# Weights of a linear-attention mixer fetched during the feed-forward ahead of it, and seven slots for the sample states

## The edit

- A first-fit allocator over several free stretches (`Regions`) lays the GLA stage's buffers into parts of SBUF. `w_in_c` is now three tiles of 1024 columns and a small one for the gate's 16 columns, each with its own semaphore. The v columns lie over the feed-forward's norm buffers, q and k over one weight buffer of its, the gate's columns over part of another.
- POOL issues the load of v in feed-forward 0 at group NG-2, tile 2, and those of the gate, `wgu`, the small constants, q and k at group NG-1, tile 1, after the down-projections of group NG-2. The load of r and of `w_out_c` stays after the fence.
- The sample states have seven slots (`RS = 7`) in both mixers. In GLA they lie over buffers that are out of use by then, each with its own event to wait for; four of the loads are issued ahead of `pool_F` of the last prompt tile.
- `wq` of cross-attention 1 is loaded from within GLA's sample section, behind the first seven state loads, and no longer after the fence.
- In HGRN2, ACT's squares for the norm of tile t+2 come right after `act_La`, ahead of `act_h_f`, `act_h_q` and `act_r`.

```diff
@@ feed-forward, POOL
             if ti == 0 and g + 1 < NG:
                 pool_ffn_load(l, g + 1)
+            if l == 0 and (g, ti) == (NG - 2, 2):
+                pool_gla_load_v()
+            if l == 0 and (g, ti) == (NG - 1, 1):
+                pool_gla_load_qk()
...
-    RS = 4
+    RS = 7
...
+    def pool_Es_load(M, b):
+        if b >= RS:
+            pool.wait_ge(M.st_s[b % RS].at(b - RS))
+        else:
+            for ev in M.slot_free(b):
+                pool.wait_ge(ev)
+        pool(G.dma_start(out=M.sS32[b % RS][:], in_=M.st_in[b].rearrange("h p d -> p h d"))).then_inc(*M.ld_s[b % RS].dma(b))
+
+    def pool_Es(M, first):
         ti = g_last
-        pool.wait_ge(M.r_ps.at(ti, 2 * M.dvc - 1))
-        for b in range(RS):
-            load(b)
+        for b in range(first, RS):
+            pool_Es_load(M, b)
+        M.between()
         for b in range(NSEQ_S):
             if b >= 2:
                 pool.wait_ge(M.U_ps.at(ti, b - 2))
             pool.wait_ge(M.ktm_ok.at(ti))
+            pool.wait_ge(M.r_ps.at(ti, 2 * M.dvc - 1))
             pool(G.tensor_scalar(M.kx[b % 2][:], M.ktm[0][:NS], msel32[:, b:b + 1], None, ALU.mult)).then_inc(*M.kx_ok.done(b))
             if b >= 1 and b - 1 + RS < NSEQ_S:
-                load(b - 1 + RS)
+                pool_Es_load(M, b - 1 + RS)
...
@@ act_hgrn
             act_La(H, t, 0)
             act_La(H, t, 1)
+            if t + 2 <= g_last:
+                act_Na(H, t + 2)
             act_h_f(t + 1)
             act_h_q(t + 1)
             act_r(H, t)
             act_h_lg(t + 1)
             act_Lu(H, t, 0)
             act_decay(H, t + 1)
-            if t + 2 <= g_last:
-                act_Na(H, t + 2)
             act_Lu(H, t, 1)
...
-    C.w = ar("w_in_c", [P, KD, 3088], BF16)
+    w_at = [f_wup_at, f_sq_at, keep.at]
+    C.w = [nc.alloc_sbuf_tensor_at(f"s_w_in_c{i}", [P, KD, 1024], BF16, offset=a) for i, a in enumerate(w_at)]
...
+    mix_sample_buffers(C, w_at[:2], [ar.at[n] for n in ("c_sq16", "a_h1", "c_vtm1", "c_S16_0", "c_eb", "c_bt", "a_h0")])
...
+    def c_slot_free(b):
+
+        return [[ss_ok.at("c", g_last)], [C.r_ps.at(g_last - 1, 3)], [o_done(C, g_last - 1)], [o_done(C, g_last - 1)],
+                [C.qt_ok.at(g_last, 1), C.eb_ok.at(g_last, "l")], [C.kt_ok.at(g_last, 1)], [C.r_ps.at(g_last, 3)]][b]
...
+    def pool_gla_load_v():
+        pool.wait_ge(ss_ok.at("f", 0, NTF - 1))
+        pool.wait_ge(h_ok.at("f", 0, NTF - 1))
+        pool(G.dma_start(out=C.w[1][:], in_=w_c[:, :, 1024:2048])).then_inc(*C.ld_w[1].dma())
+
+    def pool_gla_load_qk():
+        pool.wait_ge(dn_ok.at(0, (NG - 1) * NTF - 1, KD - 1))
+        pool(G.dma_start(out=C.wgd[:], in_=w_c[:, :, 3072:3088])).then_inc(*C.ld_gd.dma("gd"))
+        G.dma_start(out=C.wgu[:], in_=I["gla_wgu"]).then_inc(*C.ld_gd.dma("all"))
+        G.dma_start(out=C.sm[:], in_=I["gla_small"]).then_inc(*C.ld_sm.dma())
+        G.dma_start(out=C.w[0][:], in_=w_c[:, :, 0:1024]).then_inc(*C.ld_w[0].dma())
 
     def pool_gla_load():
-        wv = I["w_in_c"].rearrange("k p n -> p k n")
-        for c0 in range(0, 3088, 772):
-            G.dma_start(out=C.w[:, :, c0:c0 + 772], in_=wv[:, :, c0:c0 + 772]).then_inc(*C.ld_w.dma(c0))
-        G.dma_start(out=C.wgu[:], in_=I["gla_wgu"]).then_inc(*C.ld_w.dma("all"))
+        G.dma_start(out=C.w[2][:], in_=w_c[:, :, 2048:3072]).then_inc(*C.ld_w[2].dma())
         G.dma_start(out=C.wout[:], in_=I["w_out_c"].rearrange("k p n -> p k n")).then_inc(*C.ld_wout.dma())
+
+    def pool_wq_early():
+        pool.wait_ge(C.r_ps.at(g_last, 3))
+        pool_x_wq(1)
+
+    C.between = pool_wq_early
...
     def pool_gla():
-        for t in range(g_last):
+        for t in range(g_last - 1):
             pool_F(C, t)
-        pool_Es(C)
+        for b in range(4):
+            pool_Es_load(C, b)
+        pool_F(C, g_last - 1)
+        pool_Es(C, 4)
         pool_F(C, g_last)
```

More of the change, by code:

```diff
@@ L206, in __call__, with __init__, take @@
             return t
+    class Regions:
+        def __init__(self, *spans):
+            self.free = [list(s) for s in spans]
+            self.at = {}
+        def take(self, size):
+            for span in self.free:
+                at = (span[0] + 31) // 32 * 32
+                if at + size <= span[1]:
+                    span[0] = at + size
+                    return at
+            raise ValueError(f"SBUF: no region holds {size} bytes")
+        def __call__(self, name, shape, dt):
+            at = self.at[name] = self.take(int(np.prod(shape[1:])) * (2 if dt == BF16 else 4))
+            return nc.alloc_sbuf_tensor_at("s_" + name, list(shape), dt, offset=at)
     fences = [0]
@@ L335, in emit @@
     f_yb = [ar(f"yb{i}", [P, GS, 512], BF16) for i in range(2)]
+    f_sq_at = (ar.at + 31) // 32 * 32
     f_sq = ar("f_sq16", [P, KD, 512], BF16)
@@ L995, in mix_buffers, with mix_sample_buffers @@
         M.kx = [ar(f"{M.nm}_kx{i}", [64, 4, 128], BF16) for i in range(2)] if dvc == 2 else None
[L997 to L1003, removed]
+    def mix_sample_buffers(M, at16, at32):
+        M.sS16 = [nc.alloc_sbuf_tensor_at(f"s_{M.nm}_sS16_{i}", [P, NSEQ_S // 2, 4, M.dv], BF16, offset=a) for i, a in enumerate(at16)]
+        M.sS32 = [nc.alloc_sbuf_tensor_at(f"s_{M.nm}_sS32_{i}", [P, 4, M.dv], F32, offset=a) for i, a in enumerate(at32)]
     def mix_signals(M, past):
@@ L1096, in pe_proj @@
         for k in range(KD):
-            i = pe(T.matmul(ps, M.w[:, k, c0:c0 + m], M.h(ti, k), start=(k == 0), stop=(k == KD - 1)))
+            i = pe(T.matmul(ps, M.wcol(k, c0, m), M.h(ti, k), start=(k == 0), stop=(k == KD - 1)))
         return i
@@ L1136, in pe_v @@
                 for k in range(KD):
-                    i = pe(T.matmul(ps[:CT, :512], M.h(ti, k)[:, CT * p:CT * p + CT], M.w[:, k, 1024 + 512 * cb:1024 + 512 * cb + 512],
+                    i = pe(T.matmul(ps[:CT, :512], M.h(ti, k)[:, CT * p:CT * p + CT], M.wcol(k, 1024 + 512 * cb, 512),
                                     start=(k == 0), stop=(k == KD - 1)))
@@ L1300, in pe_Es @@
                 for b in range(NSEQ_S):
-                    i = pe(T.matmul(banks[j][:, col + 4 * b:col + 4 * b + 4], M.sS16[:, b, hd, 128 * dc:128 * dc + 128],
+                    i = pe(T.matmul(banks[j][:, col + 4 * b:col + 4 * b + 4], M.sS16[b // 8][:, b % 8, hd, 128 * dc:128 * dc + 128],
                                     M.qt16[q][:, hd, 4 * b:4 * b + 4], start=False, stop=(b == NSEQ_S - 1)))
@@ L1328, in act_Es @@
             act.wait_ge(M.ld_s[b % RS].at(b))
-            act(A.copy(M.sS16[:, b], M.sS32[b % RS][:])).then_inc(*M.S16_ok.done("s", b))
-    def pool_Es(M):
-        ti = g_last
[L1334 to L1337, removed]
-        pool.wait_ge(M.r_ps.at(ti, 2 * M.dvc - 1))
-        for b in range(RS):
-            load(b)
+            for ev in M.s16_free(b):
+                act.wait_ge(ev)
+            act(A.copy(M.sS16[b // 8][:, b % 8], M.sS32[b % RS][:])).then_inc(*M.S16_ok.done("s", b))
+    def pool_Es_load(M, b):
[6 more added lines that the diff above has]
+    def pool_Es(M, first):
+        ti = g_last
+        for b in range(first, RS):
+            pool_Es_load(M, b)
+        M.between()
         for b in range(NSEQ_S):
@@ L1455, in emit @@
     mix_buffers(H, ar, 1, F32, 2)
-    mix_sample_buffers(H, a0_at)
+    mix_sample_buffers(H, [a0_at, a0_at + 8192], [a0_at + 16384 + 2048 * i for i in range(RS)])
+    H.kx = [nc.alloc_sbuf_tensor_at(f"s_h_kx{i}", [64, 4, 128], BF16, offset=a0_at + 16384 + 2048 * RS + 1024 * i) for i in range(2)]
+    if 16384 + 2048 * RS + 2048 > 32768:
+        raise ValueError("the sample states run into the output weights")
+    H.wcol = lambda k, c0, m: H.w[:, k, c0:c0 + m]
     mix_signals(H, None)
@@ L1464, in emit @@
     H.lb_ok = sg("h_lb", dve)
+    H.slot_free = lambda b: [H.r_ps.at(g_last, 1)]
+    H.s16_free = lambda b: []
+    H.between = lambda: None
     H.ld_v = lambda: H.ld_w[2].at()
@@ L1678, in pool_hgrn @@
         pool_F(H, g_last - 1)
-        pool_Es(H)
+        pool_Es(H, 0)
         pool_F(H, g_last)
-    ar = Arena(keep.at)
     C = Mix()
     C.nm, C.scale, C.norm, C.r0 = "c", -1.0 / 16.0, 1, 2048
-    C.w = ar("w_in_c", [P, KD, 3088], BF16)
[L1687 to L1691, removed]
+    w_at = [f_wup_at, f_sq_at, keep.at]
+    C.w = [nc.alloc_sbuf_tensor_at(f"s_w_in_c{i}", [P, KD, 1024], BF16, offset=a) for i, a in enumerate(w_at)]
+    C.wout = nc.alloc_sbuf_tensor_at("s_w_out_c", [P, KD, D], BF16, offset=keep.at + 16384)
+    early = Regions((f_wdn_at, f_wdn_at + 8192))
+    C.wgd = early("w_gd", [P, KD, 16], BF16)
+    C.wgu = early("wgu", [16, 512], BF16)
+    C.sm = early("gsm", [P, 6], F32)
+    C.gn = early("gnb", [P, 2], F32)
+    C.nb = early("gnegb", [P, 4], F32)
+    ar = Regions((early.free[0][0], f_wdn_at + 8192), (keep.at + 32768, f_wup_at), (f_wup_at + 16384, f_wdn_at),
+                 (f_wdn_at + 8192, f_sq_at), (f_sq_at + 16384, nc.sbuf_usable_end))
```

(34 more changed lines are left out.)

## The computation

```
for l in (0, 1):
    h = rms_norm(x, norm_mix[l])
    even:  x += W_out_ab [HGRN2(h) | S5+GLU(h)]
    odd:   x += W_out_c GLA(h)          # h @ w_in_c gives q 512 | k 512 | v 1024 | r 1024 | low-rank gate 16
    x += cross_attend(rms_norm(x), memory K, V)     # wq, wkv, wo
    x += conv_ffn(rms_norm(x))                      # up, causal conv of width 3, silu(a)*b, down
y = rms_norm(x)

# both HGRN2 and GLA are gated linear attention, 4 heads, in chunks of 64:
#   S_t = diag(exp(log_g_t)) S_{t-1} + k_t v_t^T,   o_t = S_t^T q_t
# HGRN2: state 128 x 128 per head; GLA: state 128 x 256 per head
# a sample sequence begins with a state from memory and leaves its new one there
```

## Where the time went without the edit

| | before |
|---|---|
| median of 3 runs | 2912.34 us (2906.26 to 2983.9) |
| profiled execution, device time | 2908.69 us |
| its span, slowest core | 2907.1 us |
| spans of the eight cores | 2876.3 to 2907.1 us |
| PE busy | 2145.6 us, 74% |
| DVE busy | 1857.8 us, 64% |
| ACT busy | 1371.1 us, 47% |
| POOL busy | 655.4 us, 23% |
| chain that ended last | PE 48%, DVE 24%, ACT 11%, issue 6%, DMA 6%, POOL 4% |

### Profiler output for the unedited kernel

The page is one execution under the profiler, slowest core; times in us unless marked ns, Lnnn a source line. Parts: engine busy times, 40 slices in busy tenths (PEclk is TensorE's granted clock), DMA queues, the critical chain, the costliest instruction groups (busy, mean ns, idle before and its releaser), DMA issues.

```text
span 2907.1 us, 39302 instructions; the slowest of 8 cores (2876.3 to 2907.1 us)
## 1 busy us (share of the span) xinstructions
PE 2145.6 (74%) x14868; PEld 1157.9 (40%) x14868; DVE 1857.8 (64%) x3274; ACT 1371.1 (47%) x2539; POOL 655.4 (23%) x1274
## 2 busy tenths in 40 slices
PE   4787214344679788999994799973479789999994
PEld 3565102221334334444441566652334334444441
DVE  2666475674433388988885466654233388988887
ACT  3767213214233375555552566651233376555555
POOL 1222543662011022222211001124111022212211
PEclk9899557567889899999997899985789899999997
DMA  9000410003496731133105300015696522022103
GB/s 197 1 1 5 116 37 4 1 5 51 77 148 86 108 44 22 23 44 44 23 1 79 49 1 1 1 56 184 106 148 95 98 44 44 2 43 44 23 1 130
DMA packets 143519, 159.01 MB, mean 55 GB/s; under 512 B 7760, under 2 KB 113888, under 8 KB 143328
## 3 DMA queue, kind: packets, MB, share of 16 engines
q0 software_dynamic: 100848, 113.83, 25.6%
q1 hardware_dynamic: 42480, 42.66, 4.8%
HBM read 229.68 MB, written 28.02 MB: 89 GB/s over the span
## 4 chain that ended last, share of the span: by engine, by line
PE 48%; DVE 24%; ACT 11%; issue 6%; DMA 6%; POOL 4%; POOLq 2%; SPq 0%; DVEq 0%; ACTq 0%
PE bank L437 12%; PE bank L1097 7%; PE bank L454 6%; DVE s_cc L533 4%; PE bank L789 4%; PE bank L942 3%; DVE s_cc L535 3%; PE bank L1429 3%; DVE s_x L553 3%; PE bank L303 2%; PE bank L1137 2%; DMA s_wgu<-gla_wgu 1%; POOLq L215 1%; DVE s_hall L311 1%; DVE s_x_h L311 1%
## 5 line engine op out<-in xcount | busy, mean ns | idle before, releaser
L437 PE MATMUL bank<-s_hall,s_wup 128*128 128x512 bf16 (+1 forms) x3520 | 673.7, 352 | 64.0 <-DVE s_x L553 50.2
L437 PEld LDWEIGHTS bank<-s_hall,s_wup 128*128 128x128 bf16 x3520 | 305.6, 100 | 426.4 <-DVE s_x L553 61.0
L502 ACT COPY s_ext<-bank 128x512 f32<-128x512 f32 (+1 forms) x440 | 222.9, 507 | 316.1 <-PE bank L437 315.9
L454 PE MATMUL bank<-s_yb,s_wdn 128*128 128x512 bf16 (+1 forms) x1760 | 335.9, 346 | 28.1 <-ACT s_cc L505 24.2
L533 DVE SCALAR_TENSOR_TENSOR s_cc<-s_ext,s_cw,s_cc 128x512 f32<-128x512 f32 (+1 forms) x440 | 287.3, 653 | 78.6 <-ACT s_cc L505 71.9
L505 ACT ACTIVATE s_cc<-bank,s_cb,s_cw 128x512 f32<-128x512 f32 (+1 forms) x440 | 312.9, 713 | 0.0
L535 DVE SCALAR_TENSOR_TENSOR s_cc<-s_ext,s_cw,s_cc 128x512 f32<-128x512 f32 (+1 forms) x440 | 289.7, 658 | 15.6
L414 POOL COPY s_tail<-s_ext 128x2 f32<-128x2 f32 x352 | 120.6, 343 | 750.5 <-ACT s_ext L502 749.7
L553 DVE TENSOR_TENSOR s_x<-s_x,bank 128x512 f32<-128x512 f32 (+1 forms) x480 | 246.9, 585 | 0.0
L454 PEld LDWEIGHTS bank<-s_yb,s_wdn 128*128 128x128 bf16 x1760 | 150.0, 99 | 205.3 <-ACT s_cc L505 35.1
L513 ACT ACTIVATE s_sa<-s_cc 128x512 f32<-128x512 f32 (+1 forms) x220 | 122.2, 555 | 121.7 <-DVE s_cc L535 121.6
(11 more groups left out here) (355 smaller groups left out, 3494.1 us busy)
## 6 DMA issues: line engine op xcount, KB each, us to landing
s_wup<-ffn_up POOLq DMA_DIRECT2D x20, 1024.0 KB, 12.4
s_x_kt<-kTc POOLq DMA_DIRECT2D x32, 512.0 KB, 10.4
s_x_vt<-vc POOLq DMA_DIRECT2D x32, 512.0 KB, 8.5
s_wdn<-ffn_dn POOLq DMA_DIRECT2D x10, 1024.0 KB, 19.4
s_x<-xT SPq DMA_DIRECT2D x8, 1024.0 KB, 26.9
s_wkv<-wkv POOLq DMA_DIRECT2D x8, 1024.0 KB, 29.7
s_c_sS<-st_gla POOLq DMA_DIRECT2D x16, 512.0 KB, 4.9
gla_s<-s_c_sS SPq DMA_DIRECT2D x16, 512.0 KB, 3.6
```

What stands on the lines that cost most here:

```text
L437: i = pe(T.matmul(ps[:, :n], f_wup[r][:, k, half, 128 * j:128 * j + 128], f_hall[:, k, s0:s0 + n], start=(k == 0), stop=(k == KD - 1)))
L454: i = pe(T.matmul(ps[:, :n], f_wdn[r][:, j, 128 * oc:128 * oc + 128], f_yb[si % 2][:, j, :n], start=(j == 0), stop=(j == gs - 1)))
L502: act(A.copy(ev[:, :, 2:L + 2], pv)).then_inc(*ext_ok.done(l, si, j, half))
```

## Measured

Change in run time: -1.6%.

The kernel got 1.6% faster: the ratio of its time to the time before is 0.984 with a 95% interval of 0.982 to 0.986. The execution profiled took 2865.83 us against 2908.69 us before, 42.9 us less; the forecast was 89 us less. Medians over all runs of a kernel don't compare here, since in some runs one half of the chip ran at a lower clock; the ratios leave those out.

A forecast was written before the change was run, and what follows sets the result against it. The prediction saw waits between fences or in series on PE (weights, state slots, wq, norm) as the bound, so gains add: 39 + 20 + 10 + 10 + 10 = 89 us, 2912 - 89 = 2823 us, between 2792 and 2856.

The forecast's parts named there:

- the ring stops limiting: GLA's sample section: seven slots and four early loads end POOL's 35.4 us loss to stores, leaving DMA; gain 20 us.
- about 81: GLA's sample section: the length before, in us, from which 62 us of transfers was subtracted for a 20 us gain.
- gain of 20 us: GLA's sample section: 53.5 us of transfers, less four of 32, plus 16 us for wq, makes 62 us against about 81.
- "10 us" for cross-attention 1: Start of cross-attention 1: after the fence PE no longer waits 10.7 us for wq; gain 10 us.
- I expect 10 us of the idle 20 back: HGRN2's sample section: same ring of slots, POOL busy 39.8 of 60 us and its work stays; gain 10 us.
- PE waits 34.1 us for it: HGRN2: moving the norm's square ahead of the gates on ACT shortens PE's wait, other ACT work comes later; gain 10 us.
- The weights fetched under the feed-forward: Start of GLA: q, k, v and gate weights fetched early end a 39.5 us wait for DMA; gain 39 us.
- The other side: Moved norm costs 10 us and wq takes the sample section's gain: 49 us gained, 2863 us; within 2%, chance 0.11.

The follow-up runs named there:

- the six kernels: The kernel before, the changed kernel (0.984), and the changed kernel with four slots (0.986), wq behind the fence (0.989), loads two turns later (0.975), or both last edits (0.975).

## Looking back

### Why the prediction was wrong

**The main cause.** The forecast was 89 us, and the kernel gained 43 us. Half of what is missing (22.8 of 46 us) lies in GLA's sample section, forecast 20 us shorter and measured 2.8 us longer (95.2 against 92.4 us). The step that failed is "With seven slots and four loads issued early the ring stops limiting". It read POOL's 35.4 us of waiting for stores, which the slots were to remove, as the ring running out of slots. What set the wait was the place of the load in POOL's program. In turn b POOL issues the load that waits for the store of state b-1 and only then makes the next mask, so PE, DVE, the store and the next mask but one form a loop, at four slots as at seven. With seven slots POOL lost 35.0 us. Going back to four slots cost only 3.6 us. With seven slots kept and the loads moved two turns later, so that they wait for the store of state b-3, the section fell from 95.2 to 78.5 us, and the kernel before was beaten by 2.5% (interval 2.0 to 2.9%) in place of 1.6%; its profiled execution, 2838.42 us, lies inside the range that was forecast.

The sum of that term fails in a second place. It took the section to be as long as its transfers, 62 us, and subtracted that from "about 81" us, a figure that none of its rows gives: the window read was 85 us, and the section took 92.4 us. The 62 us were right as DMA time. The slowest core's DMA engines were busy for 0.64 of the 95 us from 1909 us on, 60.8 us, in the changed kernel, and for 0.79 of 78.5 us, 62.0 us, with the later loads. But DMA time was not what the section's length followed.

That POOL stalls whole behind a wait is seen in the trace: it was idle 3.91 us ahead of a load at 1957.86, and the mask that PE waited 5.32 us for followed it. The Trainium skill, page "PSUM — Partial Sum Buffer", section "Engine vs sequencer instructions", says that the queues of ScalarE, VectorE and GpSimdE are strict FIFO; the page "DMA: Bandwidth & Descriptors", section "Anatomy of one DMA — SWDGE (gpsimd) path", says that DMA engines do not wait on semaphores, the issuing sequencer does so before dispatch. By these rules a load with an unmet wait blocks the masks behind it, and the trace agrees.

**wq in the sample section.** wq, the query weights of cross-attention 1, was moved from behind the fence into this section. The "gain of 20 us" had its transfer in it as 16 us of DMA time that would fill up idle DMA, and "10 us" for cross-attention 1 beside it. Measured by putting its load back behind the fence, wq costs the section 8.6 us (86.6 us without it). What it gives cross-attention 1 is less certain, 7.3 us with the loads as changed and 2.9 us with the loads two turns later; cores of one kernel differ by 5 to 10 us in that stage. The forecast counted its gain full and its price only within a sum of DMA time, which was not the limit. Its price comes by latency: the longest wait of POOL for a store is 15.1 us, where it was 5.4 us before and 5.5 us with seven slots and wq behind the fence. Cross-attention 1 gained 4.1 us against before, not 10, though PE's 10.7 us wait for wq went. Over the six kernels the three with wq early took 252.7 to 255.0 us there and the three with wq behind the fence 257.9 to 261.4 us, so the sign is sure; why less than the wait came back stays open.

**HGRN2's sample section.** "I expect 10 us of the idle 20 back": 2.9 us. It is the same step that failed. POOL's wait for stores was 17.1 us with four slots and 17.4 us with seven, on the slowest core of each kernel; with the loads two turns later it was 1.3 us, and the section took 48.0 us, 18.2 us under that before. So the idle time was there to be had, but not by slots.

**The norm's squares in HGRN2.** "PE waits 34.1 us for it", counted as 10 us: 0.6 us. The wait did go, but PE stood elsewhere. The other waits of PE in the prompt tiles (60 to 290 us, slowest core), before and then changed:

```profile
PE bank L1260 <- ACT s_h_S L1242: 7.9, 8, 1.8
PE bank L1390 <- ACT s_h_osq L1368: 5.7, 8, 0.9
```

```profile
PE bank L1201 <- DVE s_x L1462: 19.1, 6, 3.6
PE bank L1281 <- ACT s_h_S L1263: 11.5, 9, 3.6
PE bank L1416 <- ACT s_h_osq L1394: 10.0, 8, 1.4
PE bank L1455 <- DVE s_h_vtm L1171: 3.7, 6, 1.1
```

A wait of 34.1 us became 19.1 us for DVE at the start of a tile, and some 12 us more than before at three other places. The step that failed is that the squares set the tile's pace. The norm has a second part on ACT, which makes 1/rms (`s_h_nrstd`) from the squares' sum, and the change left that part where it was. DVE's normalisation waits for it, and in the same tile it began at the same time in both kernels (core 0, before and then changed):

```profile
203.87 3.26 DVE L311 SCALAR_TENSOR_TENSOR s_hall<-s_x,s_norms,s_h_nrstd 128x256 bf16<-128x256 f32 x8 [0.43 <-ACT s_h_nrstd L1083]
```

```profile
203.96 4.26 DVE L330 SCALAR_TENSOR_TENSOR s_hall<-s_x,s_norms,s_h_nrstd 128x256 bf16<-128x256 f32 x8 [0.31 <-ACT s_h_nrstd L1104]
208.14 2.47 DVE L1462 TENSOR_TENSOR s_x<-s_x,bank 128x512 f32<-128x512 f32 x4
208.97 0.58 PE L1201 MATMUL bank<-s_h_qt,s_h_kt 128*128 128x128 bf16 x4 [3.62 <-DVE s_x L1462]
```

From there to the same step of the next tile it is 30.7 us before and 30.8 us in the changed kernel. Behind the normalisation DVE updates `s_x`, and that update is what PE then waits for: PE, through earlier with its own work, stands 3.62 us there. Over 60 to 290 us on core 0 PE's waits fell from 50.0 to 45.7 us in all, and its busy time rose from 178.9 to 182.8 us, so the two nearly cancel; why it rose is not known, nor why the normalisation itself takes 1.0 us longer. The sum was wrong to take part of one engine's wait as gain without asking what would release it next. No run put this one edit back or moved the second part too; that it is worth next to nothing comes from the stage's times, 295.2 us before and 293.9 to 296.2 us in the five kernels that have it, since nothing else of the change touches the prompt tiles of HGRN2.

**What was right.** The weights fetched under the feed-forward: 39 us forecast and 37.9 us measured, with no cost to the feed-forward. The wait there was for transfers alone, ended in full by an earlier issue, and what came next on PE was read off: the norm, which ended 39.5 us before.

**The other side.** The strongest way out of the forecast had the norm cost 10 us and wq take the sample section's gain, 2863 us in all. The time came near it, but that is chance, as it came by another way: wq took 8.6 us, and the rest of that gain never came.

### What to carry to other kernels

A deeper ring helps only if the refill is taken off the path too. Look at what stands behind the refill in the issuing engine's program: a load that waits for a store should come some turns later (two were enough here to bring 16.7 us; other distances, and a load issued from an engine that does nothing else, were not tried). When an engine's wait names a transfer, follow a loop of the timeline through it before calling it a lack of buffers: if the loop passes through the same store at any depth, depth shortens it little (3.6 us here for three slots more). And a wait removed on an engine is a gain only up to the next thing that would have held it there.

### What the runs showed of the hardware

A large transfer on POOL's queue delayed the small ones that SP issued behind it. With wq's transfer in the section (2 MB in bf16, 4 MB read) the first store of 512 KB was the longest piece of the section in the chain that ended last, 12.67 us in the changed kernel's core 0 (start us, us, what), where the median store of the section lands in 3.7 us:

```profile
1917.68 12.67 DMA gla_s<-s_c_sS
```

POOL's longest wait for a store on that core was 15.2 us, and 5.5 us with wq behind the fence. Moving wq out of the section shortened it by 8.6 us both with and without the loop through POOL.

Over the states' turns (79 us) the changed kernel moved 207 GB/s in 0.75 of the DMA engines' time, and that share was no sign of a limit: the same transfers went through in 16.7 us less when only POOL's order changed.

TensorE's granted clock fell about PE's waits and stayed low for a while behind them, and when the wait moved, the low stretch moved with it. In one tile of HGRN2 on core 0 PE stood 5.02 us up to 200.75 us before the change, and 3.62 us up to 208.97 us with it (the number after POOL's is the granted clock, and 0.50 is 1.2 GHz of 2.4):

```profile
199.00:204.00 5.00, 3.25 (x16) 2.34 (x17) 3.19 (x10) 4.80 (x11) 1.17 (x1) 0.50 0.00 0
```

```profile
207.00:212.00 5.00, 3.03 (x21) 2.12 (x22) 4.81 (x7) 1.75 (x4) 2.35 (x2) 0.50 0.00 0
```
